# Condition row and token sums earlier in the stream, the head projections copied to SBUF before the convolution, and a limit of three on transfers under way in the feed-forward part

## The edit

Four things. (1) The row of the condition is spread and put through SiLU in step 2, and the token sums and the spread of the pooling counts are computed in step 5; the sums of squares move from step 6 to step 7 on TensorE. (2) Turning and mixing the tokens (MIX_AT) follows two steps behind their normalisation (NORM_AT), which is spread over two steps fewer. (3) ScalarE copies a head's projections from PSUM to SBUF (`empty`, into `xa`, the buffer of `la[:, 0]`); this frees the banks for the next head, and the four taps all read SBUF. (4) From the first `ff_gate` entry on, a transfer is issued only once the one three ahead of it has landed. The plan in the program gets the jobs `empty`, `tap` and `conv` with the constants 1.1, 0.9 and 3.2 in place of 1.3 and 3.8.

```diff
--- before.py
+++ after.py
@@ -135,14 +135,17 @@
 
 
 SQUARE_STEPS = {2 + q: range(PT * q, PT * q + PT) for q in range(4)}
-SUM_STEP, ROOT_STEP, NORM_STEP = 6, 6, 7
-SPREAD_STEP, SILU_STEP = 6, 6
+ROW_STEP, TOKEN_STEP, SUM_STEP, NORM_STEP = 2, 5, 6, 7
 X_STEPS = {1 + q: q for q in range(4)}
 SQUARES = 3
-NORM_AT = [NORM_STEP + k * (2 * D // PW * KT // KC - NORM_STEP - 1) // KT for k in range(KT)]
+MIX_LAG = 2
+NORM_AT = [NORM_STEP + k * (2 * D // PW * KT // KC - NORM_STEP - 1 - MIX_LAG) // KT for k in range(KT)]
+MIX_AT = [s + MIX_LAG for s in NORM_AT]
 ORDER = stream_order()
 LAST = ("panel", PANEL_AT["down", 3], HT // KC - 1)
 PIECES = (0, 2, 3, 4)
+AHEAD = 3
+TOGETHER = ORDER.index(("panel", PANEL_AT["ff_gate", 0], 0))
 
 
 WIDE_BEFORE, PANEL_BEFORE, VEC_BEFORE = {}, {}, {}
@@ -220,8 +223,9 @@
 def wide_jobs(g):
 
     h = g - GROUPS
-    jobs = [(("act", "tap", h), 1.3, [("dve", "scan", h - 2, 1), ("pe", "four")]),
-            (("dve", "conv", h), 3.8, [("act", "tap", h)])]
+    jobs = [(("act", "empty", h), 1.1, [("dve", "scan", h - 1, 0)]),
+            (("act", "tap", h), 0.9, [("act", "empty", h), ("dve", "scan", h - 2, 1), ("pe", "four")]),
+            (("dve", "conv", h), 3.2, [("act", "tap", h)])]
     for d in range(2):
         before = (h, 0) if d else (h - 1, 1)
         jobs += [(("pe", "gates", h, d), 2.6, [("dve", "conv", h), ("act", "four_out"), ("act", "gates", *before)]),
@@ -236,7 +240,7 @@
 
     if entry[0] == "wide":
         _, g, q = entry
-        return [] if q or g == GROUPS else [("dve", "conv", g - 1 - GROUPS)]
+        return [] if q or g == GROUPS else [("act", "empty", g - 1 - GROUPS)]
     _, p, c = entry
     what, j, _ = PANELS[p]
     before = [("act", "evacuate", p - 2)] if c == 0 else []
@@ -428,6 +432,7 @@
 
         lt, ld = (place(n, lru_at, [TALL], F32, 4 * TALL * (1 + i)) for i, n in enumerate(("lt", "ld")))
         la, lb = (place(n, lru_at, [2, TALL], F32, 4 * TALL * (3 + 2 * i)) for i, n in enumerate(("la", "lb")))
+        xa = la[:, 0, :]
         square_sum = place("square_sum", lru_at, [TALL + OWN], F32, 8 * kb)
         rstd = place("rstd", lru_at, [TALL + OWN], F32, 12 * kb)
         squares = place("squares", u_at, [SQUARES, TALL], F32, 4 * kb)
@@ -526,7 +531,8 @@
         evacuated, columns_ready, columns_used = sem("evacuated"), sem("columns_ready"), sem("columns_used")
         four_ready, four_out = sem("four_ready"), sem("four_out")
         pooled_ready = sem("pooled_ready")
-        tapped, conv_done, gate_ready, gate_out = sem("tapped"), sem("conv_done"), sem("gate_ready"), sem("gate_out")
+        emptied, tapped, conv_done = sem("emptied"), sem("tapped"), sem("conv_done")
+        gate_ready, gate_out = sem("gate_ready"), sem("gate_out")
         decayed, rooted, scanned = sem("decayed"), sem("rooted"), sem("scanned")
         lru_ready = sem("lru_ready")
         gated, merge_step, scaled = sem("gated"), sem("merge_step"), sem("scaled")
@@ -567,6 +573,8 @@
                     sp.dma_start(const[:, :], const_in[:, 0:C_COUNT]).then_inc(const_landed, 16)
                     sp.dma_start(counts_flat[0:1, :], const_in[0:1, C_COUNT:NCONST]).then_inc(counts_landed, 16)
                     sp.dma_start(own_first[0:1, :], x_own_in[0:1, 0, 0:1]).then_inc(own_landed, 16)
+                if n >= TOGETHER:
+                    has_landed(sp, ORDER[n - AHEAD])
                 slot, _, before = SLOT[entry]
                 for last in before:
 
@@ -665,7 +673,7 @@
                 u = WIDE_BEFORE[entry]
                 if q == 0 and g > GROUPS:
 
-                    pe.wait_ge(conv_done, g - GROUPS)
+                    pe.wait_ge(emptied, g - GROUPS)
                 pe.wait_ge(lo_done, u + 1)
                 for i in range(4):
                     k = 4 * q + i
@@ -763,6 +771,7 @@
                     ins = pe.matmul(bank[:, 3, 0:2 * OWN], ones[:, :], tokens[:, t, :, :], start=t == 0, stop=t == T // P - 1)
                 ins.then_inc(sums_ready, 1)
                 pe.wait_ge(counts_landed, 16)
+                pe.wait_ge(c_row_ready, 1)
                 pe.matmul(bank[:, 7, 0:GROUPS * GRID_W], ones[0:1, :], counts_flat[0:1, :], start=True, stop=True).then_inc(counts_spread, 1)
 
             def turn_x(k):
@@ -770,7 +779,7 @@
                 pe.wait_ge(normed, k + 1)
                 if k == 0:
                     pe.wait_ge(ident_ready, 1)
-                    pe.wait_ge(c_row_ready, 1)
+                    pe.wait_ge(counts_out, 1)
                 else:
                     pe.wait_ge(x_turned_out, k)
                 for t in range(T // P):
@@ -792,25 +801,24 @@
             def spread_c_row():
 
                 pe.wait_ge(c_row_landed, 16)
-                pe.wait_ge(counts_out, 1)
-
-                pe.wait_ge(root1, 1)
                 for b in range(D // PW):
                     ins = pe.matmul(bank[:, 4 + b, :], ones[0:1, :], c_row[0:1, b * PW:b * PW + PW], start=True, stop=True)
                 ins.then_inc(c_row_spread, 1)
 
             pe.wait_ge(filled, 1)
             for s, (entry, tasks, _, _) in enumerate(STEPS):
-                if s == SUM_STEP:
+                if s == ROW_STEP:
+                    spread_c_row()
+                if s == TOKEN_STEP:
                     token_sums_of()
+                if s == SUM_STEP + 1:
                     squares_sums()
-                    spread_c_row()
-                if s in NORM_AT:
-                    k = NORM_AT.index(s)
+                if s in MIX_AT:
+                    k = MIX_AT.index(s)
                     turn_x(k)
                     if k:
                         mix_tokens(k - 1)
-                if s == NORM_AT[-1] + 1:
+                if s == MIX_AT[-1] + 1:
                     mix_tokens(KT - 1)
                 if s in EARLY:
                     for t in tasks:
@@ -891,17 +899,24 @@
                     act.wait_ge(columns_used, p + 1)
                     act.activation(sq2[:, PT * j:PT * j + PT, :], x2[:, PT * j:PT * j + PT, :], ACT.Square).then_inc(sq_f_done, 1)
 
+            def empty(h):
+
+                act.wait_ge(wide_used, WIDE_BEFORE["wide", GROUPS + h, 3] + 1)
+                if h:
+                    act.wait_ge(scanned, 2 * h - 1)
+                for b, a, n in ((4, 0, T), (5, T, TC)):
+                    ins = act.activation(xa[:, a:a + n], bank[:, b, 0:n], ACT.Copy)
+                ins.then_inc(emptied, 1)
+
             def tap(h):
 
-                act.wait_ge(wide_used, WIDE_BEFORE["wide", GROUPS + h, 3] + 1)
+                act.wait_ge(emptied, h + 1)
                 act.wait_ge(four_ready, 1)
                 if h >= 2:
 
                     act.wait_ge(scanned, 2 * h - 2)
-                for b, a, n in ((4, 0, T), (5, T, TC)):
-                    ins = act.activation(xcv(h)[:, a:a + n], bank[:, b, 0:n], ACT.Identity,
-                                         bias=prm_of("conv_b", h, 1), scale=prm_of("conv_w", HEADS * CONV_LEFT + h, 1))
-                ins.then_inc(tapped, 1)
+                act.activation(xcv(h)[:, :], xa, ACT.Identity, bias=prm_of("conv_b", h, 1),
+                               scale=prm_of("conv_w", HEADS * CONV_LEFT + h, 1)).then_inc(tapped, 1)
 
             def gates(h, d):
                 n = 2 * h + d
@@ -949,6 +964,8 @@
                 elif what == "four_out":
                     act.wait_ge(four_ready, 1)
                     act.activation(four_own[:, :, :].rearrange("p g n -> p (g n)"), bank[:, 3, 0:GROUPS * OWN], ACT.Copy).then_inc(four_out, 1)
+                elif what == "empty":
+                    empty(*arg)
                 elif what == "tap":
                     tap(*arg)
                 elif what == "gates":
@@ -1039,13 +1056,15 @@
             for s, (entry, _, tasks, _) in enumerate(STEPS):
                 if s in SQUARE_STEPS:
                     squares_of(SQUARE_STEPS[s])
+                if s == ROW_STEP:
+                    c_row_of()
+                if s == TOKEN_STEP:
+                    token_sums_out()
                 if s == SUM_STEP:
                     own_squares()
-                    token_sums_out()
                     root1_of()
-                    c_row_of()
-                if s in NORM_AT:
-                    x_turned_of(NORM_AT.index(s))
+                if s in MIX_AT:
+                    x_turned_of(MIX_AT.index(s))
                 if entry and entry[:2] == ("wide", GROUPS):
                     input_high(entry[2])
                 if entry and entry[0] == "wide":
@@ -1167,9 +1186,9 @@
                 for k in shifted:
                     weight = prm_of("conv_w", HEADS * k + h, 1)
                     shift = k - CONV_LEFT
-                    for b, a, n in ((4, 0, T), (5, T, TC)):
+                    for a, n in ((0, T), (T, TC)):
                         first, end = max(0, -shift), n - max(0, shift)
-                        src, dst = bank[:, b, first + shift:end + shift], xcv(h)[:, a + first:a + end]
```

(7 more changed lines are left out.)

## The computation

```python
D_MODEL, SEQ, CTX_LEN, LRU_HEADS, CONV_W, CONV_LEFT = 2048, 512, 256, 8, 4, 2   # D_FF 5632, D_IN 9216

mod = silu(c) @ w_ada + b_ada                  # 2048 -> 6 x 2048, the same for c_ctx
sh1, sc1, g1, sh2, sc2, g2 = split(mod, 6)
u_ctx = rms_norm(ctx, norm1_g) * (1 + sc1c) + sh1c
hc_f, hc_b = bidir_rglru(u_ctx @ w_in[:, :1024])       # conv of width 4, gates, scan: state for the tokens
u = rms_norm(x, norm1_g) * (1 + sc1) + sh1
xa, ya, xb, xc, gl = split(u @ w_in)
lru_out  = ((h_f + h_b) * gelu(ya)) @ w_lru_out        # (h_f, h_b) = bidir_rglru(xa), all 512 tokens
pool_out = multiscale_pool(xb) @ w_pool * pool_scale
four_out = fft2(xc).real @ w_fourier                   # over all tokens and over channels
merged = sigmoid(g_lru) * lru_out + sigmoid(g_pool) * pool_out + sigmoid(g_four) * four_out
x = x + g1 * (merged @ w_out)
v = rms_norm(x, norm2_g) * (1 + sc2) + sh2
gate, up = split(v @ w_ffn_in)
x = x + g2 * ((silu(gate) * up) @ w_ffn_out)
return rms_norm(x, norm_f_g)
```

## The kernel as it stood

| | us |
|---|---|
| time, median of 3 runs (lowest, highest) | 1071.8 (1071.15, 1074.4) |
| profiled execution, span of the slowest core (core 4) | 1087.0 |
| spans of the 8 cores in it | 1061.9 (core 6) to 1087.0 (core 4) |
| core 4: TensorE busy | 946.3 (87%) |
| core 4: VectorE busy, ScalarE busy | 378.6 (35%), 296.7 (27%) |
| core 4: HBM read | 353.98 MB, 326 GB/s over the span with what is written |

### Profiler output for the unedited kernel

The page is one execution under the profiler, slowest core; times in us unless marked ns, Lnnn a source line. Parts: engine busy times, 40 slices in busy tenths (PEclk is TensorE's granted clock), DMA queues, the critical chain, the costliest instruction groups (busy, mean ns, idle before and its releaser), DMA issues.

```text
span 1087.0 us, 9718 instructions; the slowest of 8 cores (1061.9 to 1087.0 us)
## 1 busy us (share of the span) xinstructions
PE 946.3 (87%) x3778; PEld 446.1 (41%) x3778; DVE 378.6 (35%) x565; ACT 296.7 (27%) x468; POOL 0.2 (0%) x4
## 2 busy tenths in 40 slices
PE   3699988999699898998999589899988888878886
PEld 0245543566466465655633233333332222212222
DVE  2542236775886697687442111200000000000001
ACT  2421124525474653752732410110000000000000
POOL 0000000000000000000000000000000000000000
PEclk7668877888788787887888678788888888888889
DMA  9999999999999999999999999999999999999996
GB/s 292 339 291 277 290 279 315 331 340 340 323 344 328 340 331 328 346 308 341 340 311 344 342 325 346 342 336 344 333 346 342 336 344 344 332 343 344 343 334 212
DMA packets 54194, 355.14 MB, mean 327 GB/s; under 512 B 6020, under 2 KB 6661, under 8 KB 12805
## 3 DMA queue, kind: packets, MB, share of 16 engines
q1 hardware_dynamic: 52710, 352.17, 97.2%
q10 hardware_dynamic: 1440, 2.36, 0.7%
HBM read 353.98 MB, written 0.52 MB: 326 GB/s over the span
## 4 chain that ended last, share of the span: by engine, by line
DMA 44%; PE 43%; DVE 7%; issue 3%; ACT 2%; SPq 1%; DVEq 0%; ACTq 0%
PE bank L643 23%; DMA late_raw<-in_stream 22%; DMA w_raw<-in_stream 19%; PE bank L699 4%; PE bank L678 3%; DMA w_raw<-in_small 3%; PE bank L679 3%; PE bank L681 3%; DVE w_raw L1076 2%; PE bank L789 2%; PE bank L720 2%; PE bank L640 1%; PE bank L777 1%; DVE xcv_even L1173 1%; PE bank L721 1%
## 5 line engine op out<-in xcount | busy, mean ns | idle before, releaser
L1076 DVE SCALAR_TENSOR_TENSOR w_raw<-w_raw,c_row 128x2048 f32<-128x2048 f32 x64 | 145.1, 2285 | 64.2 <-DMA w_raw<-in_stream 64.2
L851 ACT ACTIVATE turned<-bank 128x512 f32<-128x512 f32 x66 | 39.3, 597 | 460.2 <-PE bank L643 386.2
L643 PE MATMUL bank<-w_raw,own_u 128*64 128x512 f32 x424 | 122.6, 722 | 7.6 <-DVE own_u L1226 3.1
L643 PE MATMUL bank<-late_raw,v_f 128*64 128x512 f32 x392 | 112.6, 713 | 16.8 <-DMA late_raw<-in_stream 9.4
L678 PE MATMUL bank<-u_hi,w_hi 128*128 128x512 f32 (+1 forms) x256 | 102.0, 399 | 19.6 <-DVE w_lo L1068 9.7
L643 PE MATMUL bank<-w_raw,c_cols 128*64 128x512 f32 x256 | 81.8, 781 | 27.8 <-DMA w_raw<-in_stream 27.8
L699 PEld LDWEIGHTS bank<-const,turned 128*128 128x128 f32 x512 | 74.1, 224 | 59.3 <-issue 58.9
L643 PE MATMUL bank<-w_raw,v_f 128*64 128x512 f32 x312 | 89.5, 708 | 9.9 <-ACT turned L851 6.2
L679 PE MATMUL bank<-u_lo,w_hi 128*128 128x512 f32 (+1 forms) x256 | 92.8, 380 | 0.0
L1123 DVE TENSOR_TENSOR hid<-silu_f,bank 128x256 f32<-128x256 f32 x11 | 4.6, 421 | 246.7 <-PE bank L699 246.7
L699 PE MATMUL bank<-const,turned 128*128 128x64 f32 x512 | 82.4, 313 | 1.5 <-issue 1.5
(11 more groups left out here) (188 smaller groups left out, 850.3 us busy)
## 6 DMA issues: line engine op xcount, KB each, us to landing
w_raw<-in_stream SPq DMA_DIRECT2D x225, 1024.0 KB, 15.7
late_raw<-in_stream SPq DMA_DIRECT2D x94, 1024.0 KB, 33.2
w_raw<-in_small SPq DMA_DIRECT2D x36, 256.0 KB, 13.9
x_all<-in_x_all SPq DMA_DIRECT2D x4, 1536.0 KB, 23.6
gate_w<-in_gate_weights ACTq DMA_DIRECT2D x8, 256.0 KB, 8.4
late_raw<-in_stream SPq DMA_DIRECT2D x1, 512.0 KB, 35.7
late_raw<-in_stream SPq DMA_DIRECT2D x2, 256.0 KB, 26.8
const<-in_const SPq DMA_DIRECT2D x1, 420.0 KB, 20.0
```

Of the source, the lines that this page charges most:

```text
L643: ins = pe.matmul(bank[half, p % 2, :], rows, raw(entry, i * PW, PW), start=k < 2, stop=k >= last_k - 1)
L851: act.activation(turned[:, p % 2, :], bank[:, p % 2, :], ACT.Copy).then_inc(evacuated, 1)
L1076: dve.scalar_tensor_tensor(src, src, 1.0, c_row[:, :], ALU.mult, ALU.mult, accum_out=mod2[:, a - G1, t:t + 1]).then_inc(ada_v_done, 1)
```

## Expected

It took the kernel as bound by transfers at 341 GB/s from 650 us, by TensorE early on slow cores; 9 plus 2 to 3 plus 0 made 11 to 12 us, cut to 8.5: 1063.3 us, range 1055 to 1073.

## On the chip

The edit cost 8.0% of the run time.

The changed kernel takes 1157.0 us (median; 1153.2 to 1160.5), the kernel before 1071.4 us: a ratio of 1.0796, 95% interval 1.0764 to 1.0828, 8% or 86 us slower. The forecast was 1063.3 us.

The account below looks back on a forecast made before the run.

Parts of the forecast that it names:

- the sum: Gains of all parts added for the profiled core: 11 to 12 us, taken as 8.5 us for the timed runs.
- Copying first: Mixed part, at the heads' banks: shortens the 9.2 us that weight loads waited for a convolution buffer; gain 2 to 3 us.
- ScalarE has the room for the copy: Mixed part: ScalarE was said to have room for copying the heads' projections; no size of its own.
- Moving the row's spread and the token sums: First part: 9.6 us of step 6 moves to steps 2 and 5; about 9 us gained on a core like 4.
- the 15 us between profile and timing: Whole kernel: timed runs end 15 us before the profiled one, so their slowest core probably lost less; 8.5 us taken.
- the cores at the higher clock: First part: a core like 6, at clock 0.93, hardly lost transfer time and gains perhaps 1 to 2 us.
- Three transfers under way still feed the engines: Feed-forward part: three transfers of about 3.1 us each, instead of about ten, should keep the engines fed; effect 0.
- The feared loss: Transfer limit: engines run short between landing and next issue, 0.1 us on about 160 entries, 16 us back, about 1079 us.
- The strongest other side: Transfer limit: three transfers leave the engines short, giving about 1079 us; chance of a slower kernel 0.10.

Follow-up runs that it names:

- the last two runs: Changed kernel with one plan line as before, ratio 0.9987; changed kernel's own order with the copy in its own buffer, 1140.1 us in one execution.

## Review

### Why the prediction was wrong

**The main cause was not in the sum at all: the change rewrites the order of the tasks.** The change edits the costs and the dependences of a small plan inside the program, and this plan decides between which entries of the stream each engine does the jobs of the heads. One line of it says what the next head's first matmul needs: formerly the convolution of the head before, now only the copy. A job that nothing asks for may lag, and the copy in turn was said to need the scan before it. So the gates, decay, roots and scan of a head moved from before the next head's first entry to right at it, in one block with the copy, and the last two heads' jobs piled up ahead of the LRU output projection. TensorE waited 55.2 us for the copy (six waits, up to 15.2 us), 24.1 us for the last head where the kernel before had waited 11.9, and 15.3 us for a late convolution ahead of the gates; while it stood, ring slots were not freed, and the transfers fell to 0 GB/s for 10 us at a time. With that one line put back and every instruction and buffer of the change kept, the kernel took 1089.4 us beside 1089.6 for the kernel before on the same chip (ratio 0.9987, 0.9951 to 1.0023), where the change as it was costs 8.0% (measured on another chip). With the whole old order and all else changed it took 1072.4 us beside 1071.5. The prediction costed the moved and added instructions and has no word on the plan's lines in the diff: the effect of the new order stood at nothing, without a reason.

**Copying first was to shorten the wait at the heads' banks and be worth 2 to 3 us: this step failed.** It is wrong in sign as the change stands: TensorE's matmuls had waited 6.0 and 3.9 us for the convolution's two buffers, and now waited 55.2 us for the copy. With the old order and the copy in place the ratio to the kernel before is 1.0009 (0.9993 to 1.0024), without the copy 1.0024 (0.9990 to 1.0058): no gain is seen, and one of 2 to 3 us is not excluded. In the profiles of these two runs what the one wait gave back the next took: 3.7 us for the copy and 18.5 for the low part of the weights, against 12.1 for the convolution and 10.6. What the prediction had wrong is that the copy could start at once. It goes into `la[:, 0]`, which the scan of the head before still reads, so it has to wait for that scan; the tap before needed only the scans two heads back. With the changed kernel's order kept and the copy in a buffer of its own the kernel took 1140.1 us, 51 us (4.7%) over the kernel before on that chip, in place of 8.0%: the sharing costs about four tenths of the loss, by one execution, the order the rest. With a free buffer and the plan told of it the loss was 3.8%; there TensorE waited 44.4 us for the low parts of the weights (9.7 before) and again 24.1 us for the last head.

**ScalarE has the room for the copy.** Right, and beside the point: ScalarE was 26% busy and the 16 copies take 6.9 us in all. An engine's room says nothing of when its queue comes to a task.

**Moving the row's spread and the token sums to steps where TensorE waits was to be worth 9 us on a core like the slowest of the profile, and most of the 8.5 us forecast.** The move does take that work to earlier steps, but the time did not move: with only this part of the change the kernel took 1071.7 us, ratio 1.0000 (0.9983 to 1.0017). The sum was mis-sized because it started from the profiled execution, whose span was 1087.0 us where the timed median was 1071.8. Four of its cores ran from 50 to 150 us at a granted clock of 0.78, with 283 to 292 GB/s; the other four ran at 0.93 to 0.95 with 326 to 339 GB/s and ended their first part 15 to 20 us earlier. There the transfers run near the 341 GB/s of the later stretches, and TensorE's saved time is not on the path. With only the early part moved, all eight cores had 0.91 to 0.95 in that stretch and 333 to 342 GB/s, and still ended at 1061 to 1070 us. The prediction saw the 15 us between profile and timing and cut its sum to 8.5; the cores at the higher clock, in the same table, said 1 to 2, and the time said 0, with up to 2 us not excluded. Even at the low clock 9 us is not seen: in the trace of the run with only the plan's line put back two cores had 0.79 in this stretch with the early part moved, and began the modulation that ends the first part at 154.7 and 155.5 us, where the four cores at 0.78 had begun it at 158.7 to 160.3: 3 to 6 us earlier, on another chip. That the timed executions of before ran their first part at the higher clock is inferred, and not seen: they have a mean clock for the whole span only. It was 0.86 to 0.95 on every core of the 24 compared executions of before on the first chip, and 0.78 to 0.85 in the profiled one. Why the clock was lower in that profile stays open.

**Three transfers under way still feed the engines, 0 us.** Right as far as it is measured: with the limit and the early part, but no copy, the ratio is 1.0024 (0.9990 to 1.0058), which leaves room for 6 us; transfers landed 9.4 us after their issue where they had taken 33.2, and the rate from 650 to 1000 us was 340 GB/s. The feared loss of 0.1 us for each of about 160 entries, 16 us, is far outside that interval; the limit acts on 132 entries, so that price makes 13 us, outside it too. Three transfers of 1 MiB at 340 GB/s are 9.3 us, so nearly the whole 9.4 us from issue to landing is data of the three. The Trainium skill, in "DMA: Bandwidth & Descriptors", section "Anatomy of one DMA", gives a fixed cost of about 2.0 us for each transfer, told there for the GpSimd path and mostly for the completion; in these runs the 128 KB stores on the queues of SyncE and ScalarE take 1.9 to 2.3 us from issue to landing, their data included. That in the stream the two further transfers already under way cover such a cost is argued from the unchanged rate, and no run here shows it by itself.

**The strongest other side was named wrongly too.** The prediction looked for a loss in the transfers' limit, where its rows were, and gave a slower kernel one chance in ten. The diff held two better ones, in a loop of eight heads on three queues that run in order: the plan no longer asks for a head's convolution before the next head's first entry, and the copy newly depends on the scan of the previous head.

### What to carry to other kernels

Where a program places its own tasks by a plan, a change of a dependence or a cost in it is a change of the whole schedule: print the order of each queue before and after, and look for blocks that have moved together to one step, before costing a single instruction. Relaxing a requirement in such a plan can make it worse, because jobs that the old requirement pulled forward now lag until something else forces them, all at once and on the critical path. And a gain should be sized on the cores and executions that agree with the timed median: if half the cores of a profile run at a lower clock and the span is 1.4% over the timing, their rows show a problem that the timed runs need not have.

### What the runs showed of the hardware

The stream kept the same rate with three 1 MiB transfers under way as with about ten (33.2 us to landing at 3.1 us each, an estimate), 340 against 341 GB/s from 650 to 1000 us; only the time from issue to landing changed, from 33.2 to 9.4 us. The same program part ran at two granted clocks in one execution (0.78 on four cores, 0.93 to 0.95 on the others, from 50 to 150 us), and at the one TensorE was busy for 98.56 of 100 us with 283 to 292 GB/s, at the other for 94.68 with 326 to 339 GB/s. Two chips differed by 1.7% for the same kernel (1071.5 and 1089.6 us), which is why the last two runs are read by their ratio to the kernel before on the same chip.
